# Dividing the second mixer's memory maps on ScalarE at once, and letting TensorE write their product turned

## The diff under test

The maps of X items of the second mixer are divided in place before their transposes. DVE makes the two reciprocals of an item as soon as its sums are there (`memory_inverse`), and ACT then multiplies each half of the map by its reciprocal (`divide_memory`: a copy with a scale per partition, two instructions of 128x256). Both stand one slot behind the item's exponentials (`MEMORY_AT`: slots 35, 36, 39 and 40). PE's transposes wait for that division instead of for the exponentials. The product takes the path of the first mixer: v stationary, the turned map moving, heads on halves of the partitions, so that the bank holds the product already turned. `memory_out`, its semaphore `o_copied` and the four transposes of group 1 go away, and ACT's copy to `hhi` waits for the last of the four products.

```diff
-DIRECT = [k == "A" or layer == 0 for k, _, _, layer in ITEMS]
+DIRECT = [k in "AX" or layer == 0 for k, _, _, layer in ITEMS]
...
+MEMORY_AT = tuple(at + 1 for at in E_AT[1][4:8])
...
+                def divide_memory(j):
+                    i = i0 + 4 + j
+                    act.wait_ge(memory_inv, j + 1)
+                    for e in range(2):
+                        v = maps(i)[:, SEQ * e:SEQ * e + SEQ]
+                        ins = act.activation(v, v, ACT.Copy, scale=sums[:, 2 * i + e:2 * i + e + 1])
+                    ins.then_inc(pn_ready, 1)
...
                     for i in items_at(E_AT[L], h)[:1 if h == E_LATE else None]:
                         exps(i0 + i)
+                    if L == 1:
+                        for i in items_at(MEMORY_AT, h):
+                            divide_memory(i)
...
-                        act.wait_ge(y_tr, g + 1)
+                        if g == 1:
+                            act.wait_ge(pv_ready, i0 + 8)
+                        else:
+                            act.wait_ge(y_tr, g if g else 1)
...
-                def memory_out():
-                    i = i0 + 4
-                    dve.wait_ge(p_ready, SOFT[i + 3])
-                    link(dve.reciprocal(rec[:, 16:24], sums[:, 2 * i:2 * i + 8]))
-                    dve.wait_ge(pv_ready, i + 4)
-                    dve.tensor_tensor(xn[:, :, 256:512].rearrange("p r (h d) -> p r h d", d=HD),
-                                      ps[:, 1, :].rearrange("p (r h d) -> p r h d", r=RT, d=HD),
-                                      rec[:, 16:24].rearrange("p (r h) -> p r h", r=RT).unsqueeze(3)
-                                      .to_broadcast([P, RT, MH, HD]), ALU.mult).then_inc(o_copied, 1)
+                def memory_inverse(j):
+                    i = i0 + 4 + j
+                    dve.wait_ge(p_ready, SOFT[i])
+                    dve.reciprocal(sums[:, 2 * i:2 * i + 2], sums[:, 2 * i:2 * i + 2]).then_inc(memory_inv, 1)
...
+                    if L == 1:
+                        for i in items_at(MEMORY_AT, h):
+                            memory_inverse(i)
...
-                    if L == 1 and h == V_AT[1][7]:
-                        memory_out()
...
-                            pe.wait_ge(o_copied, 1)
                             pe.wait_ge(y_lo, 4 * L + 2)
...
-                    if g == 1:
-                        pe.wait_ge(o_copied, 1)
-                    else:
-                        pe.wait_ge(sub_ready, g if g else 1)
+                    pe.wait_ge(sub_ready, g if g else 1)
...
-                    if L == 1 and h in Y_TURNS:
+                    if L == 1 and h in Y_TURNS and Y_TURNS[h] != 1:
                         turn_product(Y_TURNS[h])
```

More of the change, by code:

```diff
@@ L400, in build @@
         tr_heads, heads_hi, heads_lo, qk_lo_done = sem("tr_heads"), sem("heads_hi"), sem("heads_lo"), sem("qk_lo_done")
-        o_copied = sem("o_copied")
+        memory_inv = sem("memory_inv")
         N_CONST = 21
```

## The computation

```
def memory_attention(q, k, v):
    s = jnp.einsum('bshd,bnhd->bhsn', q, k).astype(jnp.float32) * (HEAD_DIM ** -0.5)
    p = jax.nn.softmax(s, axis=-1).astype(v.dtype)
    return jnp.einsum('bhsn,bnhd->bshd', p, v)
...
        o_m = memory_attention(q_m, k_m, v_m).reshape(B, S, MEM_WIDTH)
...
        x = x + jnp.concatenate([o_s, o_m], axis=-1) @ w_out[i]
```

## Where the time went without the edit

| | |
|---|---|
| median of 3 runs | 1342.9 us (1342.3 to 1343.26) |
| the profiled execution | 1342.51 us |
| its span, first to last instruction | 1340.7 us |
| PE busy | 1335.0 us |
| DVE busy | 1070.0 us |
| ACT busy | 706.3 us |
| POOL busy | 135.4 us |
| mean granted TensorE clock | 1.000 |

### Profiler output for the unedited kernel

How to read it: one execution, slowest core, us unless ns; L and a number is a source line. 1 busy time by engine, 2 the same in 40 slices (tenths; PEclk the granted TensorE clock), 3 DMA queues, 4 the chain that set the end, 5 groups by cost and what they waited for, 6 DMA issues and landing times.

```text
span 1340.7 us, 17742 instructions
## 1 busy us (share of the span) xinstructions
PE 1335.0 (100%) x6445; PEld 1105.4 (82%) x6445; DVE 1070.0 (80%) x1882; ACT 706.3 (53%) x953; POOL 135.4 (10%) x158
## 2 busy tenths in 40 slices
PE   9999999999999999999999999999999999999999
PEld 8988888888888888887788888888888888888887
DVE  6995678778878877968678888888888788698777
ACT  6666446444464444577764444544445677644442
POOL 1352001020010000142010000100000432100000
PEclk9999999999999999999999999999999999999999
DMA  8744455675546555554346555465556442555562
GB/s 303 186 160 159 161 168 200 232 260 198 200 164 207 197 192 192 182 175 143 126 156 220 189 188 188 157 220 188 188 188 211 167 157 95 164 184 193 201 201 93
DMA packets 108817, 246.40 MB, mean 184 GB/s; under 512 B 5112, under 2 KB 9636, under 8 KB 108624
## 3 DMA queue, kind: packets, MB, share of 16 engines
q1 hardware_dynamic: 106576, 240.19, 52.7%
q0 software_dynamic: 1744, 4.70, 1.2%
q10 hardware_dynamic: 432, 0.66, 0.1%
HBM read 244.45 MB, written 1.07 MB: 183 GB/s over the span
## 4 chain that ended last, share of the span: by engine, by line
PE 97%; ACT 1%; DVE 1%; issue 0%; POOL 0%; DVEq 0%; ACTq 0%
PE ps L1765 27%; PE ps L1710 17%; PE ps L1712 16%; PE ps L1711 16%; PE ps L1770 14%; PE ps L1962 1%; PE ps L1736 1%; PE ps L2016 1%; PE ps L2000 1%; PE ps L2285 0%; DVE wlo L1568 0%; PE ps L2024 0%; PE ps L1927 0%; PE ps L2051 0%; PE ps L2057 0%
## 5 line engine op out<-in xcount | busy, mean ns | idle before, releaser
L1765 PE MATMUL ps<-whi,xx 128*128 128x512 f32 x1600 | 379.2, 389 | 0.0
L1765 PEld LDWEIGHTS ps<-whi,xx 128*128 128x128 f32 x1600 | 300.3, 188 | 62.3
L661 ACT ACTIVATE whi<-raw 128x2048 fp32r<-128x2048 f32 (+1 forms) x165 | 262.0, 1599 | 80.9 <-PE ps L1712 50.8
L1055 DVE TENSOR_TENSOR wlo<-raw,whi 128x2048 fp32r<-128x2048 f32 x105 | 239.9, 2288 | 49.1 <-ACT whi L661 48.3
L1257 DVE STREAM_TRANSPOSE sc<-sc 32x128 f32<-32x128 f32 x864 | 261.7, 303 | 12.9
L1060 DVE TENSOR_TENSOR wlo<-raw,whi 128x2048 fp32r<-128x2048 f32 x90 | 206.0, 2289 | 49.2 <-ACT whi L669 48.3
L669 ACT ACTIVATE whi<-raw 128x2048 fp32r<-128x2048 f32 x90 | 171.8, 1909 | 67.0 <-PE ps L1770 67.0
L1710 PE MATMUL ps<-whi,hhi 128*128 128x512 f32 (+1 forms) x506 | 198.2, 392 | 0.0
L1770 PE MATMUL ps<-wlo,xx 128*128 128x512 f32 x800 | 197.6, 389 | 0.0
L1712 PE MATMUL ps<-whi,hlo 128*128 128x512 f32 (+1 forms) x506 | 196.7, 389 | 0.0
L1711 PE MATMUL ps<-wlo,hhi 128*128 128x512 f32 (+1 forms) x506 | 196.5, 388 | 0.0
(11 more groups left out here) (293 smaller groups left out, 1196.7 us busy)
## 6 DMA issues: line engine op xcount, KB each, us to landing
raw<-in_ffn_gate_up SPq DMA_DIRECT2D x88, 1024.0 KB, 5.1
raw<-in_ffn_w_down SPq DMA_DIRECT2D x44, 1024.0 KB, 4.9
raw<-in_w_in SPq DMA_DIRECT2D x40, 1024.0 KB, 5.1
raw<-in_gate_up SPq DMA_DIRECT2D x22, 1024.0 KB, 5.1
raw<-in_w_out SPq DMA_DIRECT2D x12, 1024.0 KB, 4.9
raw<-in_w_down SPq DMA_DIRECT2D x11, 1024.0 KB, 5.0
raw<-in_w_mem_kv SPq DMA_DIRECT2D x4, 1024.0 KB, 5.2
raw<-in_w_proj_a SPq DMA_DIRECT2D x2, 1024.0 KB, 5.1
```

Of the source, the lines that this page charges most:

```text
L661: ins = act.activation(whi[:, slot, v], raw[:, slot, v], ACT.Copy)
L1055: dve.tensor_tensor(wlo[:, u % 3, v], raw[:, u % 3, v], whi[:, u % 3, v], ALU.subtract)\
L1765: pe.matmul(ps[:, banks[r], :], x(4 * half + k, P * r, P)[part], whi[:, slot, 512 * k:512 * k + 512], start=half == 0 and k == 0 and part ...
```

## Expected

PE was taken to bound the kernel (97% of the chain). Waits 2.14 + 1.35 + 0.36, less 0.17, 1.32 and 0.35 gained, gave +2.0 us on 1342.5 or 1342.9: 1344.7 us, range 1342.5 to 1346.4.

## Measured

Change in run time: +0.17%.

| | before | after |
|---|---|---|
| median of 19 runs each | 1342.9 us (1342.3 to 1345.08) | 1345.18 us (1344.68 to 1348.35) |
| the profiled execution, its span | 1342.51 us, 1340.7 us | 1344.78 us, 1343.0 us |
| ratio of the runs, 95% interval | | 1.0017 [1.0011, 1.0024] |

The change costs 2.3 us, 0.17%. The interval is clear of 1, and the ratio lies under the 0.2% that the prediction called the smallest difference that can be told. The prediction was 1344.7, with 1342.5 to 1346.4 as its range.

The account below looks back on a forecast made before the run.

Parts of the forecast that it names:

- PE turns X0: PE's transposes of the first of four memory items (X0 to X3) wait for ACT's division: 2.14 us lost.
- DVE's turned heads: DVE's L1579, waiting for ACT's L983, moves by four divisions' 1.60 us, from 1103.30 to 1104.90.
- PE turns X2: PE's transposes of the third memory item wait for its late reciprocal on DVE and ACT's division: 1.35 us lost.
- PE turns X3: PE's transposes of the fourth memory item wait for ACT's copy of X2's from the shared PSUM bank: 0.36 us lost.
- a pair of products, with the entry: Sixteen product matmuls on PE, entry into 64-column use included: 1.30 us instead of 1.96, saving 0.66.
- lateness behind it all: PE's net delay after X3, its products and the dropped transposes: +2.0 us.
- The chain of waits: PE waits at X0, X2 and X3 behind ACT and DVE, losing 2.14, 1.35 and 0.36 us; chance 0.76.
- The price of a division: On ACT, one 128x256 scaled copy takes 0.50 us, with 0.40 from one to the next.
- The first pair's saving: The 0.66 us saved on PE's products of X0 and X1 buys nothing, since PE runs into X2's wait.
- Only the first wait counts: Rival: X2's reciprocal is not pushed back on DVE, so PE loses only 2.14 at X0; +0.3 us, chance 0.12.
- No wait at all: Rival: X0's division is done by 1099.76, so PE never waits and the change plainly saves; -1.7 us, chance 0.05.
- The clock falls: Rival: the pause at X0 drops PE to 1.2 GHz, costing 2.0 us more; +4.0 us in all, chance 0.07.

Follow-up runs that it names:

- the third experiment: Changed kernel with X2's reciprocal moved behind DVE's head sums, X3's to slot 39's top, X2 divided right behind its exponentials: 1344.01 us, ratio 1.0008.
- the version with all moves: Changed kernel with tile 7's rotation behind X0's and X1's scores, all four reciprocals early, half a weight slot behind the turned heads: 1342.29 us, ratio 0.9994.

## Looking back

### Why the prediction was right

Step by step, with the profile's offset of 0.37 taken out of after's rows:

| step | predicted | measured |
|---|---|---|
| ACT begins the first division | 1100.96 | 1100.94 |
| PE turns X0 | 1101.90 | 1101.91 |
| DVE's turned heads | 1104.90 | 1104.86 |
| X2's reciprocal | 1111.49 | 1111.46 |
| PE turns X2 | 1112.67 | 1112.61 |
| ACT's copy of X2 | 1115.42 | 1115.35 |
| PE turns X3 | 1116.07 | 1116.08 |
| a pair of products, with the entry | 1.30 | 1.35 |
| lateness behind it all | 2.0 | 2.06 |

**The chain of waits** is the one forecast, in its three places and with the releasers named. That it is a chain, and on what each link hangs, the experiments show: the first on ACT's place (2.00 to 0.25 with the scores early), the second on the reciprocal's place in DVE's list (gone with the reciprocal early) and on DVE's lateness behind ACT (with X0's division 1.7 us earlier, X2 came 1.7 us earlier). The third is named for ACT's copy by its row, and no run took it away alone. The price of a division, from the one row of the same form in the first layout, holds: two in 0.91 us, four in 1.71, so 0.50 and 0.40 apart.

**The first pair's saving buys nothing**, as the working had it; doubled work there changed nothing.

**What was mis-sized** is small. A pair saves 0.61 us, not 0.66. The working took 0.061 us for a matmul from the start of the group of 24 to the next row, and that stretch holds the way out too. From the doubled pair the pace is 0.88 / 16 = 0.055, and 1.79 - 8 x 0.055 gives the 1.35 measured. X2's wait, 1.35 in the sum, cost 1.18 in lateness: the row behind the first pair is 1108.60 - 0.37 - 1106.64 = 1.59 late, X2 1112.61 - 1109.84 = 2.77. It reads 0.95 in the list of waits, which begins at the modelled end of the last matmul. At the product transposes 0.12 came back, not 0.17 (0.49 behind X2's instead of 0.61). None of these moves PE's later rows, since ACT and not PE sets when X2 and X3 start; only the second pair's 0.05 reaches the end, 2.06 instead of 2.0.

**What the sum did not hold** is the offset. It arises in the first 8 us of the execution, ahead of anything that the change touches. PE's timeline before, then after:

```profile
4.84 1.07 PE L2035 MATMUL ps<-cst,res 128*128 128x128 f32 x8
5.74 1.50 PE L2024 MATMUL ps<-pr 128*128 128x128 f32 x12
```

```profile
4.81 1.56 PE L2045 MATMUL ps<-cst,res 128*128 128x128 f32 x8
6.20 1.50 PE L2034 MATMUL ps<-pr 128*128 128x128 f32 x12
```

Eight matmuls take 0.90 us to the next row in the one and 1.39 in the other, and 0.90 to 1.73 in the experiments. From 150 us on the offset of after stays at 0.37 to 0.39 up to the memory items. Both profiled executions lie 0.4 us under the median of their kernel, so of the 2.3 us between the medians some 1.9 belong to the memory items, which the prediction put at 2.0, and the rest to the start. With one trace of a kernel it can't be told whether the start goes with the kernel or with the execution.

**The rivals.** *Only the first wait counts* falls with the 0.95 us that PE waits at X2 and the 1.09 that ACT waits there. *No wait at all* falls too. The prices of both were wrong beside that. The prediction gave the first +0.3, while the third experiment, in which neither X2 nor X3 waits, comes to +1.03 by the medians. It gave the second -1.7, counting both pairs, while the kernel without any division comes to -0.96 by the rows and -0.84 by the medians. The step that failed in both is the missing check of the first pair's saving against DVE's turned heads, though the 0.17 us of waiting at the product transposes stood in the working. *The clock falls* did not happen. Behind the longest wait the dense matmuls at 1103.44 and 1103.67 stand 0.23 us apart, as they do without a wait, and the granted clock of the stretch from 1097 to 1120 is the full one:

```profile
1097.00:1120.00 23.00, 19.71 (x136) 15.15 (x135) 19.11 (x50) 20.16 (x58) 8.52 (x9) 1.00 0.26 92
```

(Columns: the stretch and its length; busy time and instructions of PE, PEld, DVE, ACT and POOL; granted clock; DMA share and GB/s.) For the first 4.8 us, where the prediction saw a slow pace, the profile gives 1.00 too, so there only the pace speaks for a lower level. The prediction's 0.236 and 0.108 us are of matmuls of 128 and of 64 moving columns; the eight of 128 columns in 0.90 us shown above, 0.11 each, make the same comparison with one shape. The rule of the Trainium skill, TensorE: Matmul & The Clock Gate, section on the HAM clock gate, that the throttled level is the default and activity releases it, is not contradicted: one pause of 2.0 us in dense work did not bring the lower level back here.

By the rule of the Trainium skill, TensorEngine Tiling (Array Packing), section Key Properties, that a change of the tiling mode drains TensorE, the gain was open between 0.35 and 1.67 us. The trace agrees with a price for it, without showing what it consists of: 0.33 us from the last dense matmul at 1107.25 to the first product, where two dense ones stand 0.23 apart. Measured is a gain of 2 x 0.61 + 0.35 = 1.57 us of PE's time.

**What stays open.** Whether the version with all moves is faster than the kernel before: 0.67 us lies within the interval. And why the start takes longer by the offset of 0.34 to 0.92 us; no run looked at it. It was taken out of every lateness, but it stands in the spans.

### What to carry to other kernels

On a kernel that one engine bounds, a piece of work that is moved to an idle-looking engine is priced by what stands behind it in that engine's list, not by that engine's busy share: ACT was busy for 53% of the span, and four divisions, 1.71 us together in one full stretch, moved everything behind them. Taking the wait away and leaving the work gave nothing back, while moving the work's inputs earlier gave back 2.9 of the 3.0 us that the kernel without the division lies under the change. The inputs count as the work does: X2's reciprocal made a wait by its place in DVE's list even where DVE was not late. And a saving ahead of a wait is worth nothing, so each saving should be followed to the next row that waits before it goes into a sum.

### What had not been expected of the hardware

Behind a wait, four transposes took longer to the next row than the same ones in a running stream of dense matmuls: 0.49 us for X0 in after (1102.28 to 1102.77) and for X2 (1112.98 to 1113.47), against 0.44 for X0 before and 0.43 for X2 in the version with all moves (1110.69 to 1111.12). That some 0.05 us come with every restart is not shown. X3's transposes, which follow matmuls of another shape, took 0.38 behind their wait in after (1116.45 to the dense matmul at 1116.83) and 0.42 without one before (1113.05 to 1113.47). What the difference consists of no run looked at.
